# First norm's sums moved behind the eighth modulation slab, x and constants sent for behind the last one

### What is the reference?

```python
for l in range(DEPTH):
    shift, scale, gate = jnp.split(jax.nn.silu(c) @ ada_w[l] + ada_b[l], 3, axis=-1)
    shift_c, scale_c, gate_c = jnp.split(jax.nn.silu(c_ctx) @ ada_w[l] + ada_b[l], 3, axis=-1)
    h = rmsnorm(x, norm_g[l]) * (1.0 + scale[:, None]) + shift[:, None]
    hc = rmsnorm(xc, norm_g[l]) * (1.0 + scale_c) + shift_c
    ...
```

### Which lines change?

The sums of the first norm move in the programs of TensorE and ScalarE from ahead of the first modulation slab to between the eighth and the ninth (c == 7 and c == 8). ScalarE's wait for the context half of x moves with them. The squares get other scratch columns, since the old ones overlap the row that the modulation writes. The GpSimd queue sends for the constants and the latent half of x once slab 15 is used up, not slab 12. VectorE waits for the constants behind the 16 gate tiles and not ahead of them.

```diff
--- before.py
+++ after.py
@@ -120,7 +120,7 @@
         self.st = self.place("stat", o + 4360, 16)
         self.low = o + 4376
         self.rest = self.low + 8192
-        self.sq = [self.scr[:, 0:1024], self.scr[:, 1024:2048]]
+        self.sq = [self.scr[:, 1024:2048], self.scr[:, 3072:4096]]
         self.yb = [self.scr[:, 2048 + 256 * i:2304 + 256 * i] for i in range(4)]
 
         self.sqr = [self.yb[0:2], self.yb[2:4]]
@@ -705,7 +705,6 @@
     a.do.activation(K.sil, K.col("c"), ACT.Exp, scale=-1.0).then_inc(*K.act.up(("exp", 0)))
     a.wait_ge(*K.dve.of(("silu", 0)))
     a.do.activation(K.sil, K.col("c_ctx"), ACT.Exp, scale=-1.0).then_inc(*K.act.up(("exp", 1)))
-    a.wait_ge(*K.load["xctx"].of("xctx"))
 
 
 def dve_start(K):
@@ -730,7 +729,7 @@
 def pool_start(K):
 
     g = K.g
-    g.wait_ge(*K.prod.of(("slab", ("ada", 0, 12))))
+    g.wait_ge(*K.prod.of(("slab", ("ada", 0, 15))))
     g.do.dma_start(K.cst, K.D["const1"]).then_inc(*K.load["const1"].up("const1", 16))
     g.do.dma_start(K.X[:, :, 0:256], r3(K.D["xin"], 16)[:, :, 0:256]).then_inc(*K.load["xin"].up("xin", 16))
 
@@ -838,6 +837,7 @@
 
 
 def act_norm1(K):
+    K.a.wait_ge(*K.load["xctx"].of("xctx"))
     act_norm_sum(K, ("n1", 0, 1), x_at(K, 1), 16, 2048, 1e-6)
 
 
@@ -1061,13 +1061,13 @@
 
 def dve_gates(K, l, s):
     v, p = K.v, K.first["gate", l, s]
-    v.wait_ge(*K.load["const1"].of("const1"))
     dve_feed(K, p)
     for n in range(16):
         dve_feed(K, ahead(K, p + n))
         dve_sum(K, p + n, K.M[:, n, :]).then_inc(*K.dve.up(("gsum", l, s, n)))
         v.wait_ge(*K.act.of(("gate", l, s, n)))
         v.do.tensor_tensor(K.M[:, n, :], K.M[:, n, :], K.sg[n % 2], ALU.mult).then_inc(*K.dve.up(("gate", l, s, n)))
+    v.wait_ge(*K.load["const1"].of("const1"))
     for what in ("pool", "four"):
         for n in range(4):
             p = K.first[what, l, s, n // 2] + n % 2
@@ -1400,8 +1400,9 @@
 
 def pe_block1(K):
     pe_start(K)
-    pe_norm(K, ("n1", 0, 1), 16)
     for c in range(16):
+        if c == 8:
+            pe_norm(K, ("n1", 0, 1), 16)
         pe_ada(K, 0, c)
         pe_turning(K)
         K.turning = (0, c)
@@ -1417,8 +1418,9 @@
 
 def act_block1(K):
     act_start(K)
-    act_norm1(K)
     for c in range(16):
+        if c == 8:
+            act_norm1(K)
         act_row(K, 0, c)
     for l, s in ((0, 1), (0, 0), (1, 1), (1, 0)):
         act_norm1_parts(K, l, s)
```

### What does the profiler show before the change?

How to read it: one execution, slowest core, us unless ns; L and a number is a source line. 1 busy time by engine, 2 the same in 40 slices (tenths; PEclk the granted TensorE clock), 3 DMA queues, 4 the chain that set the end, 5 groups by cost and what they waited for, 6 DMA issues and landing times.

```text
span 4491.8 us, 58254 instructions
## 1 busy us (share of the span) xinstructions
PE 4131.8 (92%) x24034; PEld 3441.7 (77%) x24034; DVE 2739.7 (61%) x3981; ACT 1828.3 (41%) x2847; POOL 1521.9 (34%) x711
## 2 busy tenths in 40 slices
PE   5898999999999986787989999998899998999998
PEld 3776887778778874565878888887667887888887
DVE  0436634873588965554866445478896678554557
ACT  1435434643454432121544333343364545343434
POOL 0322432233234400000424444444464442444443
PEclk8998999999999997776999999999776999999999
DMA  8653665356434510001445555555201543545543
GB/s 361 263 209 116 268 237 216 132 182 245 169 114 170 203 49 1 1 1 37 188 151 188 187 188 188 188 188 187 76 1 53 194 185 131 188 187 188 188 184 135
DMA packets 53464, 711.34 MB, mean 158 GB/s; under 512 B 5968, under 2 KB 8144, under 8 KB 10832
## 3 DMA queue, kind: packets, MB, share of 16 engines
q1 hardware_dynamic: 47664, 684.15, 40.3%
q0 software_dynamic: 3472, 21.37, 1.2%
q10 hardware_dynamic: 2064, 2.10, 0.1%
HBM read 705.50 MB, written 2.10 MB: 158 GB/s over the span
## 4 chain that ended last, share of the span: by engine, by line
PE 76%; DVE 15%; ACT 4%; DMA 2%; issue 2%; POOL 0%; DVEq 0%; ACTq 0%; SPq 0%; POOLq 0%
PE ps L349 40%; PE ps L350 20%; DVE pieces L311 2%; DMA ring<-in_ada 2%; PE ps L758 2%; ACT pieces L295 1%; PE ps L2315 1%; DVE r L1139 1%; PE ps L3109 1%; PE ps L3110 1%; DVE opa L538 1%; PE ps L2339 1%; PE ps L2332 1%; PE ps L3132 1%; PE ps L3133 1%
## 5 line engine op out<-in xcount | busy, mean ns | idle before, releaser
L349 PE MATMUL ps<-opa,pieces 128*128 128x512 f32 x6192 | 2245.5, 406 | 68.3 <-DVE pieces L311 42.7
L329 POOL TENSOR_TENSOR pieces<-ring,pieces 128x1024 fp32r<-128x1024 f32 x539 | 1351.6, 2508 | 2601.7 <-ACT pieces L295 2556.3
L350 PE MATMUL ps<-opa,pieces 128*128 128x256 f32 x6192 | 1741.2, 281 | 0.0
L295 ACT ACTIVATE pieces<-ring 128x1024 fp32r<-128x1024 f32 (+1 forms) x1110 | 1098.6, 1036 | 895.7 <-PE ps L350 889.0
L349 PEld LDWEIGHTS ps<-opa,pieces 128*128 128x128 f32 x6192 | 1170.9, 189 | 362.9 <-issue 54.2
L350 PEld LDWEIGHTS ps<-opa,pieces 128*128 128x128 f32 x6192 | 1177.5, 190 | 8.3 <-issue 4.8
L349 PE MATMUL ps<-opb,pieces 128*128 128x512 f32 x2560 | 909.9, 397 | 25.3 <-DVE pieces L311 19.6
L311 DVE TENSOR_TENSOR pieces<-ring,pieces 128x1024 fp32r<-128x1024 f32 (+1 forms) x571 | 707.5, 1239 | 265.0 <-ACT pieces L295 262.5
L350 PE MATMUL ps<-opb,pieces 128*128 128x256 f32 x2560 | 725.9, 284 | 0.0
L349 PEld LDWEIGHTS ps<-opb,pieces 128*128 128x128 f32 x2560 | 483.3, 189 | 146.6 <-DVE x L391 20.2
L350 PEld LDWEIGHTS ps<-opb,pieces 128*128 128x128 f32 x2560 | 484.0, 189 | 0.1
(11 more groups left out here) (471 smaller groups left out, 4193.5 us busy)
## 6 DMA issues: line engine op xcount, KB each, us to landing
ring<-in_up SPq DMA_DIRECT2D x64, 2048.0 KB, 8.0
ring<-in_down SPq DMA_DIRECT2D x64, 2048.0 KB, 8.0
ring<-in_win SPq DMA_DIRECT2D x56, 2048.0 KB, 8.0
ring<-in_ada SPq DMA_DIRECT2D x48, 2048.0 KB, 12.2
ring<-in_wout SPq DMA_DIRECT2D x24, 2048.0 KB, 8.1
ring<-in_evin SPq DMA_DIRECT2D x18, 2048.0 KB, 7.9
ring<-in_evout SPq DMA_DIRECT2D x8, 2048.0 KB, 8.0
ring<-in_xkv SPq DMA_DIRECT2D x8, 2048.0 KB, 8.1
```

The costliest lines, as they stand in the source:

```text
L295: a.do.activation(K.parts_of(p)[0][:, s, :], w[:, s, :], ACT.Copy).then_inc(*K.hi.up((p, h)))
L329: g.do.tensor_tensor(lo[:, s, :], w[:, s, :], hi[:, s, :].bitcast(F), ALU.subtract).then_inc(*K.lo2.up(p))
L349: pe.do.matmul(b[:, 0:512], hi[:, k, :], op[:, 512 * k:512 * k + 512], start=i == 0, stop=False)
L350: t = pe.do.matmul(b[:, 0:256], lo[:, k, :], half(op, 0, k), start=False, stop=i == kt - 1)
```

### How long did it take before?

| | before |
|---|---|
| median of three runs | 4493.14 us |
| time of the profiled execution | 4493.5 us |
| span in the profile | 4491.8 us |
| PE busy | 4131.8 us (92%) |
| DVE busy | 2739.7 us (61%) |
| ACT busy | 1828.3 us (41%) |
| POOL busy | 1521.9 us (34%) |
| chain that ended last: PE | 76% |
| chain that ended last: DVE, ACT, DMA | 15%, 4%, 2% |

### What happened to the run time?

New time over old: 0.9966, so close to no change.

The changed kernel takes 4481.97 us (median of 20 runs, 4465.29 to 4496.63), the kernel before 4495.65 us beside it (20 runs, 4476.06 to 4513.35). The ratio is 0.9966 with a 95% interval of 0.9955 to 0.9978: faster by 0.34%, 10 to 20 us of 4496.

A forecast was written before the change was run, and what follows sets the result against it. The opening was taken as bound by the DMA stream of modulation slabs, idle while TensorE does the norm. The sixteenth slab comes 18 us earlier, less about 5 for a new pause: 13 us won, 4480 us, range 4470 to 4490.

The forecast's parts named there:

- The fourth slab lands at about 29 us: Opening: with TensorE freeing the first slab early, the fourth lands one slab time after x, about 29 us, not 44.6.
- A slab takes 5.0 us of stream: Opening: each modulation slab takes 5.0 us of the DMA stream, from nine slabs in 45 us in the old profile.
- 89 us was forecast: Opening: on an unbroken stream the sixteenth slab, twelve after the fourth, lands at 89 us, against 107.35 us.
- x is in place when the norm comes: Opening: x's landing at 24.4 us, taken from the old profile, comes before the norm's new place behind slab 8.
- The eighth slab is used up at 51.5 us: Opening: slab 8 used up at 51.5 us, then the norm for 9.67 us or up to twice that, ending at 62 to 66.
- 64 to 70 forecast: Opening: the ninth slab, first behind the moved norm, is used up at 64 to 70 us.
- 72 to 78 forecast: Opening: the twelfth slab, sent for only after the ninth is used up, lands at 72 to 78 us, not 69.
- The new pause costs 3 to 9 us, say 5: Opening: the norm between slabs 8 and 9 delays sending for the twelfth, giving back 3 to 9 us, say 5.
- The moved sends give 3 us: Opening's last slabs: some 3 us, within the 18, lost before to the constants and latent x, which now come behind them.
- All that follows keeps the gain: Behind slab 16: the same work, bound by TensorE, starts 13 us earlier and keeps that gain.
- The forecast 13 us: Behind slab 16: everything starts 13 us earlier, from the sixteenth slab's 18 us less about 5 for the new pause.
- Slower if the constants and the latent x starve the first gate slabs or hold GpSimd's first splits: Start of gate projection: these cost more than the 13 us won, then about 4500 us; slower by over 0.5%: chance 0.04.

### Why was the prediction right, and which of its steps were not?

The time: 4480 us was forecast (4470 to 4490), 4482 us came. The main cause of the gain is that the stream of 2 MB weight slabs no longer stands still while TensorE waits for x (its context half, 2 MB) and sums it. Putting the norm back ahead of the first slab, and nothing else, left a kernel at 0.9991 of the time before (0.9974 to 1.0008) whose first gate matmul was at 125.3 us. Moved, it was at 115.8 us. Putting only the sends of the constants and the latent x back gave 120.6 us and 0.9972 (0.9958 to 0.9987). Read at the last slab's start, 11.1 us were won: 7.8 to 7.9 us by the norm's move and 3.2 to 3.3 us by the sends'. The other 2.5 us up to the first gate matmul are the granted clock. Over the whole kernel the two intervals of the norm's move, 0.9974 to 1.0008 without it and 0.9955 to 0.9978 with it, overlap a little, so the size of each part rests on single traces.

Step by step:

- *The fourth slab lands at about 29 us, since TensorE frees a slot before x is there.* Right: TensorE took the first slab at 12.4 us, and the fourth was ready at 28.6 us, not 44.6. But the prediction got its 29 us by putting the fourth slab one slab time behind x's landing at 24.4 us, and x landed 28 us after that slab. By 28.6 us x had moved 1.51 of its 2.10 MB, so not all of it was ahead of the fourth slab: the right number with a wrong order behind it.
- *A slab takes 5.0 us of stream.* Near: from the fourth slab at 28.6 us to the eighth at 49.5 us it was 5.2 us each, with x's bytes among them. Unbroken at 4.89 us each from there (the last two in the changed kernel started that far apart), the sixteenth would have started at 88.7 us, by this estimate; 89 us was forecast.
- *x is in place when the norm comes, since it landed at 24.4 us before.* This step was wrong: x landed at 56.7 us. Its 1 KB packets took turns with the slabs' 16 KB packets, 328 to 328 between 12 and 24 us. In the kernel before, the three slabs of the ring had run out at 22 us, and x then had the engines to itself (648 packets of 1 KB in 2 us). With slabs coming all the time it never got them (54 packets in the same 2 us). The Trainium skill, page "DMA: Bandwidth & Descriptors", section "Queues, rings and completion order", says that a DMA engine goes round the queues that have work and changes from one to the next after a whole packet. The trace agrees in that the turns were equal in packets and not in bytes; that such a packet is the one that the profile counts, here a row of 1 or 16 KB, no run shows.
- *The eighth slab is used up at 51.5 us, and the norm then holds TensorE 9.67 us, or up to twice that at the low clock, to 62 to 66 us.* The sum is short: twice 9.67 us would end at 71 us. The eighth slab was used up at 52.9 us, the norm took 8.64 us with 3.5 us for x in front, and it ended at 65.8 us. The ninth slab was used up at 67.6 us (64 to 70 forecast), and the twelfth, sent for at 67.7 us, was ready at 75.8 us (72 to 78 forecast). That these fell inside their ranges is in part luck: the wait for x stayed hidden in a range that was wide for another reason, the clock.
- *The new pause costs 3 to 9 us, say 5.* It cost 7.5 us (96.2 less 88.7), the term that was sized too small. With 12 of the 16 sums left out the last slab started at 92.6 us, so the norm's length accounts for 3.6 us of the 7.5. What makes up the other 3.9 us was not isolated; in that run TensorE still waited 3.2 us for x, and the ninth slab took 1.2 us more at a lower clock. With x sent in the slabs' own queue TensorE waited 0.84 us, but the eighth slab was ready 3.5 us later, the stream's pause was as long (182 GB/s from 60 to 72 us, against 183), and the gate projection started at 117.1 us, 1.3 us later. Cutting the norm into quarters between four slabs gave 0.8 us (115.0 us).
- *The moved sends give 3 us.* Right for the stream: 3.2 to 3.3 us at the last slab's start, whether the norm stood early or late. At the first gate matmul it was 4.2 to 4.8 us. With the sends put back alone, 1.6 us of the 4.8 were the granted clock at the last slab: its 32 matmuls took 3.49 us at 0.55 there and 1.94 us at 1.00 in the changed kernel.
- *All that follows keeps the gain.* Shown as far as the trace can: 13.7 us at the first gate matmul, 13.9 us at 1153 us, and the ratio of the full times, 0.9966 of 4496 us, is 15 us with an interval of 10 to 20 us. The forecast 13 us was made of other parts: the last slab 11.1 us earlier and not 13, and 2.5 us more between its start and the first gate matmul (19.6 us, not 22.1), because the last slab's matmuls and the small ones that turn its row into columns ran at the full clock. With either part put back alone that slab ran near the low clock (a granted clock of 0.53 and 0.55; 0.50 in the kernel before). The prediction had no term for the clock there, so that 13.7 us lie so near to 13 is luck: the last slab came about 2 us later than forecast, and the clock gave about as much back.
- *Slower if the constants and the latent x starve the first gate slabs or hold GpSimd's first splits.* It didn't happen: the latent x landed 19.0 us after its send, and from 120 to 160 us TensorE was busy all the time.

In the one pair of profiles the gain shrinks to 2 us by the end. The two profiles part in stages that the change doesn't touch: from 1500 to 2100 us the granted clock was 0.84 before and 0.82 after, from 3150 to 3450 us 0.68 and 0.65. The twenty executions of the changed kernel spread over 31 us in the same manner, with a mean clock of 0.942 in the fastest (a span of 4464.0 us) and 0.934 in the slowest (4495.3 us).

### What carries over to other kernels?

A ring of buffers stops its stream when its first user is held up: whatever the consuming engine does ahead of the first slab costs stream time once the ring is full, and moved between slabs it costs only what the slabs in flight don't cover. Here it paid to do the work that needs another load later, between two slabs (7.8 us), and to send for loads that nobody needs yet behind the stream's last slab (3.3 us). A load's landing time in the old profile doesn't carry over when the stream beside it changes: count its packets, not only its bytes.

### What did the runs show of the hardware?

The same 2 MB load of x took 23.7 us beside three slabs and 55.9 us beside a stream that didn't pause meanwhile. Its queue moved 1.07 MB from 12 to 24 us in the one and 0.34 MB in the other, there one 1 KB packet for each slab packet. The slabs meanwhile kept 4.85 MB in 12 us of the 5.19 MB in all. Put in the slabs' own queue behind the third slab, x landed 24.1 us after its send, and the fourth slab was ready 3.5 us later (32.07 us, not 28.59).

The granted clock changed a fixed amount of TensorE's work by a factor of nearly two: the last slab's 32 modulation matmuls took 1.94 us in the changed kernel at a granted clock of 1.00 (2.4 GHz) and 3.64 us in the kernel before at 0.50 (1.2 GHz). With the small matmuls behind them that was 2.5 us of the opening.
